# Forgetting attention: the rounded high part of every odd step cast on ScalarE, low parts taken one step later

### Which function is being tuned?

```python
def _forgetting_attn(q, k, v, F_q, F_k, q_pos, k_pos):
    s = jnp.einsum('bqhd,bkhd->bhqk', q, k, preferred_element_type=jnp.float32) * (DH_B ** -0.5)
    s = s + jnp.swapaxes(F_q, 1, 2)[..., :, None] - jnp.swapaxes(F_k, 1, 2)[..., None, :]
    s = jnp.where(q_pos[:, None] >= k_pos[None, :], s, NEG_INF)
    p = jax.nn.softmax(s, axis=-1)
    return jnp.einsum('bhqk,bkhd->bqhd', p.astype(v.dtype), v)
```

### Which lines change?

On every odd step the cast of the high part moves from VectorE to ScalarE, where it stands behind the exponential of the following step. On VectorE the subtraction of step n-1 now stands behind the cast of step n (where n is even) instead of directly behind its own cast. Two semaphores, `hi_act` and `hi_dve`, tell the subtraction that its high part is there; the waits for free buffers are kept.

```diff
+    on_act = lambda n: n % 2 == 1
+    act_casts = lambda n: sum(on_act(x) for x in range(n + 1))
+    dve_casts = lambda n: sum(not on_act(x) for x in range(n + 1))
...
             @block.scalar
...
+                    def cast(n):
+                        w = 512 - P * max(0, steps[n][2] - 4 * steps[n][1])
+                        if n >= PR:
+                            act.wait_ge(pv_done, i * N + (n - PR + 1))
+                        act.wait_ge(p_done, i * N + (n + 1))
+                        nc.scalar.activation(parts[HI][:, n % PR, 0:w], pf[:, n % PR, 0:w], ACT.Copy).then_inc(hi_act, 1)
+
                     for n, (s, g, kt) in enumerate(steps):
...
                         nc.scalar.activation(pf[:, n % PR, 0:w], s_ps[:, n % 4, 0:w], ACT.Exp,
                                              bias=bias[s][:, kt:kt + 1]).then_inc(p_done, 1)
+                        if n >= 1 and on_act(n - 1):
+                            cast(n - 1)
                         if n - LATE in ends:
                             take(n - LATE)
+                    if on_act(N - 1):
+                        cast(N - 1)
                     take(N - 1)
 
             @block.vector
...
+                    def cast(n):
+                        w = 512 - P * max(0, steps[n][2] - 4 * steps[n][1])
+                        dve.wait_ge(p_done, i * N + (n + 1))
+                        if n >= PR:
+                            dve.wait_ge(pv_done, i * N + (n - PR + 1))
+                        nc.vector.tensor_copy(parts[HI][:, n % PR, 0:w], pf[:, n % PR, 0:w]).then_inc(hi_dve, 1)
+
+                    def low(n):
+                        w = 512 - P * max(0, steps[n][2] - 4 * steps[n][1])
+                        if on_act(n):
+                            dve.wait_ge(hi_act, i * (N // 2) + act_casts(n))
+                        else:
+                            dve.wait_ge(hi_dve, i * (N // 2) + dve_casts(n))
+                        if n >= PR:
+                            dve.wait_ge(pv_done, i * N + (n - PR + 1))
+                        nc.vector.tensor_tensor(parts[LO][:, n % PR, 0:w], pf[:, n % PR, 0:w],
+                                                parts[HI][:, n % PR, 0:w].bitcast(F32), ALU.subtract).then_inc(split_done, 1)
...
-                    for n, (s, g, kt) in enumerate(steps):
-                        w = 512 - P * max(0, kt - 4 * g)
-                        dve.wait_ge(p_done, i * N + (n + 1))
-                        if n >= PR:
-                            dve.wait_ge(pv_done, i * N + (n - PR + 1))
-                        step.inc(nc.vector.tensor_copy(parts[HI][:, n % PR, 0:w], pf[:, n % PR, 0:w]))
-                        step.wait(dve)
-                        nc.vector.tensor_tensor(parts[LO][:, n % PR, 0:w], pf[:, n % PR, 0:w],
-                                                parts[HI][:, n % PR, 0:w].bitcast(F32), ALU.subtract).then_inc(split_done, 1)
+                    for n in range(N):
+                        if not on_act(n):
+                            cast(n)
+                        if n >= 1:
+                            low(n - 1)
                         if n - LATE - 2 in ends:
                             finish(n - LATE - 2)
+                    low(N - 1)
                     finish(N - 1)
```

More of the change, by code:

```diff
@@ L1362, in attention_b @@
         acc_read, turned_done, o_done = sem("acc_read"), sem("turned_done"), sem("o_done")
+        hi_act, hi_dve = sem("hi_act"), sem("hi_dve")
         stored = [sem("stored0"), sem("stored1")]
@@ L1439, in _ @@
                 with dve.Fori(0, TURNS) as i:
-                    step = Tally(dve_step, i * (N + NG))
+                    step = Tally(dve_step, i * NG)
+                    def cast(n):
[14 more added lines that the diff above has]
+                                                parts[HI][:, n % PR, 0:w].bitcast(F32), ALU.subtract).then_inc(split_done, 1)
                     def finish(m):
@@ L1450, in finish @@
                                                 recip[:, G % 2, :].unsqueeze(2).to_broadcast([P, GROUP, dv]), ALU.mult).then_inc(o_done, 1)
-                    for n, (s, g, kt) in enumerate(steps):
-                        w = 512 - P * max(0, kt - 4 * g)
-                        dve.wait_ge(p_done, i * N + (n + 1))
-                        if n >= PR:
-                            dve.wait_ge(pv_done, i * N + (n - PR + 1))
-                        step.inc(nc.vector.tensor_copy(parts[HI][:, n % PR, 0:w], pf[:, n % PR, 0:w]))
-                        step.wait(dve)
-                        nc.vector.tensor_tensor(parts[LO][:, n % PR, 0:w], pf[:, n % PR, 0:w],
-                                                parts[HI][:, n % PR, 0:w].bitcast(F32), ALU.subtract).then_inc(split_done, 1)
+                    for n in range(N):
[3 more added lines that the diff above has]
+                            low(n - 1)
                         if n - LATE - 2 in ends:
                             finish(n - LATE - 2)
+                    low(N - 1)
                     finish(N - 1)
-                    assert step.n == N + NG
+                    assert step.n == NG
             @block.tensor
```

### Where does the old version spend its time?

How to read it: one execution, slowest core, us unless ns; L and a number is a source line. 1 busy time by engine, 2 the same in 40 slices (tenths; PEclk the granted TensorE clock), 3 DMA queues, 4 the chain that set the end, 5 groups by cost and what they waited for, 6 DMA issues and landing times. The chain is left out here.

```text
span 3348.2 us, 37178 instructions
## 1 busy us (share of the span) xinstructions
PE 2970.9 (89%) x12679; PEld 2172.0 (65%) x12679; DVE 1646.3 (49%) x2786; ACT 998.3 (30%) x1732; POOL 187.8 (6%) x177
## 2 busy tenths in 40 slices
PE   5799999949999999588878788969999798689999
PEld 1588888827777777366655566657777433278886
DVE  2422336541213265355558867758888522354443
ACT  1311222231111122244540087755555311211110
POOL 1000002200000022210000000000000100000000
PEclk9799999969999999755555589989999899799999
DMA  5233356332224452433312645444543343343431
GB/s 213 93 101 94 114 169 179 89 123 92 93 70 125 140 168 83 112 81 83 84 26 51 130 111 134 99 88 87 114 99 74 132 136 123 134 162 129 134 125 55
DMA packets 271659, 372.37 MB, mean 111 GB/s; under 512 B 77311, under 2 KB 168575, under 8 KB 259553
## 3 DMA queue, kind: packets, MB, share of 16 engines
q1 hardware_dynamic: 270418, 370.24, 39.3%
q0 software_dynamic: 1056, 0.13, 0.1%
q10 hardware_dynamic: 42, 0.25, 0.0%
HBM read 259.48 MB, written 111.07 MB: 111 GB/s over the span
## 5 line engine op out<-in xcount | busy, mean ns | idle before, releaser
L452 PE MATMUL proj_z<-proj_w_hi,h_hi 128*128 128x512 f32 (+1 forms) x1632 | 646.4, 396 | 0.0
L452 PE MATMUL proj_z<-proj_w_hi,h_lo 128*128 128x512 f32 (+1 forms) x1632 | 640.5, 392 | 0.0
L452 PE MATMUL proj_z<-proj_w_lo,h_hi 128*128 128x512 f32 (+1 forms) x1632 | 638.8, 391 | 0.0
L1069 DVE TENSOR_REDUCE max_neg_top<-max_s_ps 128x1 f32<-128x128 f32 (+15 forms) x256 | 320.8, 1288 | 203.5 <-PE max_s_ps L1103 203.4
L452 PEld LDWEIGHTS proj_z<-proj_w_hi,h_lo 128*128 128x128 f32 (+1 forms) x1632 | 299.0, 183 | 76.9
L452 PEld LDWEIGHTS proj_z<-proj_w_lo,h_hi 128*128 128x128 f32 (+1 forms) x1632 | 299.7, 184 | 73.2
L452 PEld LDWEIGHTS proj_z<-proj_w_hi,h_hi 128*128 128x128 f32 (+1 forms) x1632 | 299.2, 183 | 72.1
L1099 PE MATMUL max_s_ps<-max_k,max_q 128*128 128x512 f32 (+2 forms) x320 | 195.4, 611 | 72.0 <-ACT max_junk L1057 48.8
L1431 ACT ACTIVATE att_b_pf<-att_b_s_ps,att_b_bias 128x512 f32<-128x512 f32 (+1 forms) x320 | 193.6, 625 | 160.2 <-PE att_b_s_ps L1482 81.3
L1057 ACT ACTIVATE max_junk<-max_s_ps,max_neg_top 128x128 f32<-128x128 f32 (+15 forms) x128 | 149.5, 1168 | 180.2 <-DVE max_neg_top L1069 176.8
L1459 DVE TENSOR_TENSOR att_b_p_lo<-att_b_pf,att_b_p_hi 128x512 fp32r<-128x512 f32 (+1 forms) x320 | 196.0, 612 | 11.0
(11 more groups left out here) (306 smaller groups left out, 4944.9 us busy)
## 6 DMA issues: line engine op xcount, KB each, us to landing
proj_w_raw<-in_w_in SPq DMA_DIRECT2D x192, 256.0 KB, 3.5
scratch_mixes<-proj_out SPq DMA_DIRECT2D x64, 256.0 KB, 2.2
mrg_mix<-scratch_mixes SPq DMA_DIRECT2D x16, 1024.0 KB, 4.8
ada_w<-in_w_ada SPq DMA_DIRECT2D x8, 1536.0 KB, 7.9
norm_x_in<-in_x_prompt SPq DMA_DIRECT2D x4, 2048.0 KB, 7.7
scratch_gates<-proj_out SPq DMA_DIRECT2D x32, 256.0 KB, 2.0
scratch_v_hi<-proj_v_hi SPq DMA_DIRECT2D x32, 256.0 KB, 2.1
scratch_v_lo<-proj_v_lo SPq DMA_DIRECT2D x32, 256.0 KB, 2.4
```

Source lines behind the costliest of these rows:

```text
L452: ins = nc.tensor.matmul(out, left(*lt), right(*rt), start=first and n == 0, stop=last and n == len(terms) - 1)
L1069: nc.vector.tensor_reduce(neg_top[:, u, qt:qt + 1], s_ps[:, at:at + (qt + 1) * P], AX.X, ALU.max, negate=True).then_inc(max_done, 1)
```

### How long did it take before?

| what | value |
|---|---|
| time, median of three | 3349.78 us |
| profiled execution: its time, its span | 3349.78 us, 3348.2 us |
| busy in the span: TensorE, VectorE, ScalarE | 2970.9, 1646.3, 998.3 us |
| the stage of the change, first to last exponential | 2253.3 to 2626.8 us |

### What was expected?

The prediction took TensorE to set the pace in the changed stage. Late products at 28 group ends cost 28 x 1.1 = 31 us, less for four narrower ends and less 2 regained: about 29 us, giving 3379 us, range 3361 to 3391.

### Did it help?

Change in run time: +1.6%.

The changed kernel takes 3404.42 us (median of four runs, 3402.46 to 3406.44) beside 3350.38 us of the kernel before on the same chip: 1.0161 times as long, 95% interval 1.0143 to 1.0180, or 54 us. The profiled execution took 3406.44 us, its span is 3404.7 us.

A forecast was written before the change was run, and what follows sets the result against it.

The forecast's parts named there:

- TensorE sets the pace, and a lighter VectorE gives nothing back.: Changed stage: TensorE busy 363.24 of 375.00 us; taking casts off VectorE gives back at most 9.5 us, put at 2.
- In the middle of a group the longer chain just fits.: Mid-group odd steps: next exponential, copy and subtraction just fit into the three steps that the scores run ahead.
- At a group's end the cast on ScalarE stands behind the copy and the next exponential, 2.5 us, and delays one product by 1.1 us, 28 times, 29 us in all.: Group ends: cast of e+2 follows copy and exponential of e+3, 2.5 us; 28 x 1.1 = 31, net about 29 us.
- One product per end is late.: Group ends: only the product of e+2 was counted as late, about 1.1 us at each of 28 ends.
- The place of the cast on ScalarE is the reason for the stop at e+2.: Step e+2: its cast, behind the copy and the exponential of e+3 on ScalarE, makes its product about 1.1 us late.
- The way to the other side: with VectorE lighter, the copy finds its product earlier.: Group ends: earlier product for the copy hides the late cast, the 9.5 us come back, 3341 us; chance of faster 0.07.

### Why the prediction had the direction right and the size wrong

Call e the last step of a group, and e+2 and e+4 the second and the fourth step behind it. The main cause: the change puts three instructions of the forgetting attention into orders in which they wait for the work at a group's end. The cast of e+2 on ScalarE and the low part of e+2 on VectorE wait for the copy of the sums, and the low part of e+4 waits, behind the division, for TensorE's transposes. TensorE, busy for 363 of 375 us of that stage and bound to its own order, therefore stops twice at each of 28 group ends, before the products of e+2 and of e+4. The two stops cost 30.6 and 22.3 us of the stage's 52.9. With those three orders put right at the group ends alone (28 casts, 28 low parts and the divisions), and half of the casts still on ScalarE, the kernel took 3347.33 us beside 3348.05 before: 1.0002, interval 0.9984 to 1.0020.

- *TensorE sets the pace, and a lighter VectorE gives nothing back.* Right. With the casts shared and all stops gone the time is that of before, although VectorE is busy for 261 us of the stage instead of 313.
- *In the middle of a group the longer chain just fits.* Right: the 80 steps that lie at least seven behind one end and three ahead of the next took 2.2 to 2.3 us more together in each kernel with casts on ScalarE, and 0.1 us less with none there.
- *At a group's end the cast on ScalarE stands behind the copy and the next exponential, 2.5 us, and delays one product by 1.1 us, 28 times, 29 us in all.* The chain measured 2.57 us, and the steps e+2 took 30.6 us more. The sum for this place was right, in part by luck: it had two terms that were off in opposite directions: from the start of the exponential to that of the cast 0.57 us passed, not 0.69, and from there to the subtraction 0.75, not 0.60.
- *One product per end is late.* This is the step that failed. The prediction followed only the cast. "Low parts one step later" also moved the division by the sums ahead of the low part of step e+4; the division waits for TensorE's transposes (46.9 us at 32 ends, before 11.8 at 8 of them), and TensorE then waits for the low part behind it, 0.59 us at the end whose timeline was read. The prediction put this at nothing; its 22.3 us are the missing term: 3379 + 22 = 3401, beside 3404 measured. With the division alone put one step later the kernel took 3384.88 us, within 6 us of the forecast of 3379, and lost 29.9 us in the stage, where 29 were forecast.
- *The place of the cast on ScalarE is the reason for the stop at e+2.* Half right; the prediction had missed another path to the same stop. On VectorE the low part of e+2 stood behind the cast of e+3, which waits for the exponential behind the copy. With the division moved one step later, putting the cast of e+2 ahead of the copy brought the time from 3385 to 3374 us (the steps e+2 gave back 5 us of it and the whole stage 2.7; the rest lay outside the stage), putting the low part of e+2 ahead of the next cast left it at 3387, and both together gave 3347. With no cast on ScalarE at all and only the low parts late the kernel still took 3395 us. So the lag of the low parts is enough for most of the loss, and the cast on ScalarE is enough for the stop at e+2.
- *The way to the other side: with VectorE lighter, the copy finds its product earlier.* It did not: the 32 copies waited 22.9 us for it, before 23.0.
- *The range, 3361 to 3391 us,* allowed for other sizes of the one stop, not for a second one.

The Trainium skill ("TensorE: Matmul & The Clock Gate", section "Architectural detail: the array is 16× 32×32, not 1× 128×128") says that ScalarE and VectorE work through their queues strictly first in, first out. The traces agree: in the kernel with the cast of e+2 ahead of the copy and the division later, VectorE stood idle for 1.55 us in front of a cast that waited, while the subtraction behind it had had both of its inputs for over a microsecond.

What stays open: whether casts on ScalarE with the low parts of no step late would be level too; only the order at the group ends was put back.

### What carries over to other kernels?

When an instruction is moved by one step in an engine's order, list what now stands in front of every other instruction of that engine at the irregular places (group ends, where copies and divisions slip in), not only what stands in front of the one that moved. Before mending a wait, look for a second path that ends just short of it: here two paths ended 0.1 to 0.3 us apart, mending one gave at most 5 of 30 us, and mending both gave all. And ask what relieving an engine can give: beside TensorE, 97% busy, some 50 us taken off VectorE, 84% busy, gave nothing back, and the latency paid for it cost 54 us.

### What did the runs show of the hardware?

ScalarE's copy of 128x512 from SBUF to fp32r took 631 ns, where VectorE's cast of the same tile takes 425, so the move added 68 us of busy time to one engine for 60 taken from the other. The Trainium skill ("VectorE: DVE Perf Modes", section "The TRN2 errata — SBUF-src ops pay a fixed extra latency per instruction") gives 224 cycles and, without a faster mode, one for each element at 1.2 GHz for a copy from SBUF to SBUF, an estimate of 613 ns from that page; the trace agrees within 3%.

Durations of neighbouring instructions on ScalarE overlap: the cast began 0.57 us after an exponential of 0.68 us (2391.07 to 2391.64), and the next exponential 0.52 us after a cast of 0.63 us (2391.64 to 2392.16). So in these timelines an instruction in the middle of a chain on ScalarE cost the distance to the next start, 0.1 us less than its row.
